# A hybrid encoder layer: differential attention moved from the branch projections into the gate projection

### What does this kernel compute?

```python
proj = u @ w_in
rw_seg, q, k, v, gate_a, gate_b = jnp.split(proj, col_split, axis=-1)
rw_seg = centred_token_shift(rw_seg, mu_prev, mu_next)
y_a = rwkv7_branch(rw_seg, ...)            # recurrence in both directions, 16 heads of 64, group norm
# y_b = diff_attention_branch(q, k, v, ...):
q, k = rope(q) * 64 ** -0.5, rope(k)       # 16 half heads of 64
lam = exp(sum(lambda_q1 * lambda_k1)) - exp(sum(lambda_q2 * lambda_k2)) + lam_init
p = softmax(einsum('bqhd,bkhd->bhqk', q, k))
amap = p[:, :, 0] - lam * p[:, :, 1]       # 8 heads, two maps each
o = einsum('bhqk,bkhd->bqhd', amap, v)     # value heads of 128
y_b = rms_norm(o, subln_g) * (1 - lam_init)
merged = sigmoid(gate_a) * (y_a @ w_branch_a) + sigmoid(gate_b) * (y_b @ w_branch_b)
h = h + rms_norm(merged @ w_out, mix_post_g)
```

### What does the change do?

Attention as a whole is executed among the 64 slots of the gate projection. Queries and keys are loaded, roped on VectorE and turned at slots 6 to 12; the eight half rounds start at slots 14, 20, 26, 32, 38, 43, 48 and 53. The z solve is spread over slots 13 to 41 (8 to 30 before), its gathers come every two slots (three before), and its products use one PSUM bank. The attention's tiles lie where the betas of the recurrence were; the betas go to DRAM during the projection before and come back behind the last half round. The heads of branch two go to DRAM and are read back during the recurrence. The projection of branch one has its slots without attention between them and uses both pairs of PSUM banks; the preparation of its first four slots moves into the recurrence. The recurrence's first product waits for one pair of PSUM banks of the gate projection, not for both. Cut to its core:

```diff
...
-IN_ROPE, IN_HEADS = 4, (2, 2, 0)
...
+                  for w, pairs in ((w_branch_a, 2), (w_branch_b, 2)))
...
+    beta_dram = scratch("beta_dram", (P, NM, T))
+    yt_dram = scratch("yt_dram", (P, 8, T))
...
+        s_z, (z, zt, ra, rb, xin, mx, su, os_, _, gst_g, yts) = room(
+            ("z", [P, C + 1, C]), ("zt", [P, HC * HC]), ("ra", [P, RW]), ("rb", [P, RW]), ("xin", [P, 4, RW]),
+            ("mx", [P, 2, 2]), ("su", [P, 2, 2]), ("os_", [P, 16]), ("z_gap", [P, 168]),
+            ("gst_g", [P, 2, NT, CW]), ("yts", [P, 4, P]))
+        qk = [xin[:, i, :].rearrange("p (n t) -> p n t", t=P) for i in range(4)]
+        kt_ = xin[:, 2:4, :].rearrange("p i (n t) -> p n i t", t=P)
+        am, ov = rb[:, 0:2 * T].rearrange("p (v t) -> p v t", v=2), rb[:, 2 * T:4 * T].rearrange("p (v i) -> p v i", v=4)
...
+        s_a, (_, pex, amt, va) = room(("a_gap", [P, QSLOTS, C]), ("pex", [P, 2, 2, T]), ("amt", [P, 4, T]),
+                                      ("va", [P, NT, RW]))
...
-        Z_FIRST, Z_LAST, ZS_AT, VZ_AT, Z12_AT, ZG_STEP = 8, 30, 36, 42, 44, 3
+        Z_FIRST, Z_LAST, ZS_AT, VZ_AT, Z12_AT, ZG_STEP = 13, 41, 46, 51, 52, 2
+        TURN_AT = (6, 8, 10, 12)
+        S_AT = (14, 20, 26, 32, 38, 43, 48, 53)
...
+            def exps(n):
+
+                if n == 0:
+                    act.wait_ge(beta_out, 16 * 4)
+                act.wait_ge(mx_ready, n + 1)
+                if n:
+                    act.wait_ge(am_ready, n)
+                for v in range(2):
+                    for s in range(2):
+                        last = nc.scalar.activation(pex[:, v, s, :], ps[:, 4 + s, v * T:(v + 1) * T], ACT.Exp, scale=0.125,
+                                                    bias=mx[:, v, s:s + 1], accum_out=su[:, v, s:s + 1])
...
             for k in range(GATE_SLOTS):
                 fill(1)
+                if k - RING in TURN_AT:
+                    turned_out(TURN_AT.index(k - RING))
+                if k == TURN_AT[0] + RING:
+                    for b in range(2):
+                        act.wait_ge(n_out[b], 32 * (NM // 2))
+                for n in range(8):
+                    if k - RING == S_AT[n] + 1:
+                        exps(n)
+                    if k - RING == S_AT[n] + T_LATE:
+                        maps_out(n)
+                    if n % 2 and k - RING == S_AT[n] + PV_LATE:
+                        squares(n // 2)
+                    if n % 2 and k - RING == S_AT[n] + HEADS_LATE:
+                        heads_out(n // 2)
                 for g in range(ZG):
...
+            heads_out(3)
             gate_out(p_gate.turns - 1, 1)
-            ahead(p_ya)
...
+                if m < RING:
+                    ahead(p_ya, [m])
...
-            fill(LEAD + IN_ROPE)
-            act.wait_ge(lam_sum, 1)
...
+            for i in range(2):
+                nc.scalar.activation(ythi[:, 4 * i:4 * i + 4, :], yt[:, 4 * i:4 * i + 4, :], ACT.Copy).then_inc(yb_hi, 1)
+                fill(1)
...
+            for k in range(slots):
+                if k == slots - 2:
+                    dve.wait_ge(z12_mm, ZG)
+                    ends(0)
+                    ends(1)
+                if k >= RING:
+                    split_lo(p_gate)(p_gate.n0 + k, 0, k // p_gate.slots, k % p_gate.slots)
+                if k in TURN_AT:
+                    i = TURN_AT.index(k)
+                    dve.wait_ge(xin_in[i], 16)
+                    rope(V, xin[:, i, :], i % NT, ra[:, :], rb[:, :], roped, i, dve)
+                for n in range(8):
+                    if k - RING == S_AT[n]:
+                        maxima(n)
+                    if k - RING == S_AT[n] + 2:
+                        maps(n)
+                    if n % 2 and k - RING == S_AT[n] + PV_LATE:
+                        head_squares(n // 2)
+                    if n % 2 and k - RING == S_AT[n] + PV_LATE + 1:
+                        norm_heads(n // 2)
+                for s in range(steps_by(k), steps_by(k + 1)):
+                    step(s)
+
...
+                if m < RING:
+                    ahead(p_ya, [m])
...
+            gn_center(NPAIR - 1)
             gn_scale(NPAIR - 2)
...
+            def yb_low(i):
+                dve.wait_ge(yb_hi, i + 1)
+                V.tensor_tensor(ytlo[:, 4 * i:4 * i + 4, :], yt[:, 4 * i:4 * i + 4, :],
+                                ythi[:, 4 * i:4 * i + 4, :].bitcast(F32), ALU.subtract).then_inc(yb_lo, 1)
...
+            def turn_qk(i):
+                pe.wait_ge(roped, 2 * i + 2)
+                if i >= 2:
+                    pe.wait_ge(qk_turned, i - 1)
+                for n in range(NPAIR):
+                    last = nc.tensor.transpose(ps[:, 4 + 2 * (i % 2) + n // 4, (n % 4) * P:(n % 4 + 1) * P],
+                                               xin[:, i, n * P:(n + 1) * P], ident)
+                last.then_inc(qk_t, 1)
...
+            def scores(n):
+
+                t, hd = n // 4, 2 * (n % 4)
+                if n == 0:
+                    pe.wait_ge(qk_turned, 4)
+                else:
+                    pe.wait_ge(ex_p, n)
+                for v in range(2):
+                    for s in range(2):
+                        r = slice(C * s, C * (s + 1))
+                        last = mm(ps[:, 4 + s, v * T:(v + 1) * T], qk[t][r, hd + v, :], kt_[r, hd + v, :, :],
+                                  start=True, stop=True)
+                last.then_inc(sc_mm, 1)
...
+            def transpose_maps(n):
+                pe.wait_ge(am_ready, n + 1)
+                if n:
+                    pe.wait_ge(amt_ready, n)
+                if n >= 2 and n % 2 == 0:
+                    pe.wait_ge(yb_out, n // 2)
+                for v in range(2):
+                    for k in range(NT):
+                        last = nc.tensor.transpose(ps[:, 6, v * T + k * P:v * T + (k + 1) * P],
+                                                   am[:, v, k * P:(k + 1) * P], ident)
+                last.then_inc(am_t, 1)
...
             fill = filler(in_steps(p_gate, from_u(p_gate, None), [], []))
             for k in range(GATE_SLOTS):
                 fill(1)
+                if k in TURN_AT:
+                    turn_qk(TURN_AT.index(k))
+                for n in range(8):
+                    if k == S_AT[n]:
+                        scores(n)
+                    if k == S_AT[n] + T_LATE:
+                        transpose_maps(n)
+                    if n % 2 and k == S_AT[n] + PV_LATE:
+                        values_by_maps(n // 2)
+                    if n % 2 and k == S_AT[n] + HEADS_LATE:
+                        transpose_heads(n // 2)
...
-            for b in range(2):
+            def gates_out(b):
...
+                if c == 0 and m in (0, 4, 8):
+                    pe.wait_ge(beta_in[m // 4], 16)
...
+            gates_out(0)
             for c in range(NC_):
                 alpha_beta(0, c)
+            gates_out(1)
...
-            fill(IN_ROPE - 1)
...
-            scores(0)
-            scores(1)
-            for g in range(4):
-                transpose_maps(2 * g)
-                if g < 3:
-                    scores(2 * g + 2)
-                transpose_maps(2 * g + 1)
-                if g:
-                    transpose_heads(g - 1)
-                if g < 3:
-                    fill(IN_HEADS[0])
-                    scores(2 * g + 3)
-                    fill(IN_HEADS[1])
-                values_by_maps(g)
-            transpose_heads(3)
...
+            fill(15)
...
+            def park(i):
+                pool.wait_ge(q_ready, 4 * i + 4)
+                pool.dma_start(beta_dram[:, 4 * i:4 * i + 4, :], beta[:, 4 * i:4 * i + 4, :]).then_inc(beta_out, 16)
...
+            load_x(0)
             pool.wait_ge(n_out[0], 32 * (NM // 2))
             pool.wait_ge(n_out[1], 32 * (NM // 2))
-            pool.wait_ge(bon_out, 16 * NPAIR)
             pool.dma_start(z[:, 0:C, :].rearrange("p c t -> p (c t)"),
                            n_dram.rearrange("h m c s t -> (h m c) (s t)")).then_inc(z_in, 16)
+            for i in range(1, 4):
+                load_x(i)
...
+            def load_z(g):
                 pool.wait_ge(slots_used, p_gate.n0 + ZS_AT + ZG_STEP * g)
                 ms = slice(NM // ZG * g, NM // ZG * (g + 1))
                 for h in range(2):
                     pool.dma_start(zs[C * h:C * (h + 1), PER_ZG * g:PER_ZG * (g + 1), :],
                                    z_dram[h, ms].rearrange("m c s t -> s (m c) t")).then_inc(zs_in[g], 16)
...
+            store_gates(range(0, 2))
+            rms(0)
+            store_gates([2])
+            store_heads(0)
+            store_gates([3])
+            rms(1)
+            store_heads(1)
...
+            load_z(0)
+            load_z(1)
+            rms(2)
+            load_z(2)
+            store_gates([5])
+            load_z(3)
+            store_heads(2)
+
+            def unpark(i, m0, m1):
+                pool.dma_start(beta[:, m0:m1, :], beta_dram[:, m0:m1, :]).then_inc(beta_in[i], 16)
+
```

(214 more changed lines are left out.)

238 lines of the change are left out of this document (80 added, 158 removed).

### What does the profiler show before the change?

One profiled execution on the slowest core, in us unless ns is written; L12 is line 12 of the kernel. 1 busy time (PEld: TensorE's weight loads), 2 busy tenths in 40 slices (PEclk: granted clock), 3 DMA queues, 4 the chain that ended last, 5 costly groups with the idle time before them and its releaser, 6 DMA issues.

```text
span 2472.6 us, 32643 instructions
## 1 busy us (share of the span) xinstructions
PE 2367.8 (96%) x12491; PEld 1938.4 (78%) x12491; DVE 1353.1 (55%) x1615; ACT 1067.9 (43%) x1417; POOL 140.7 (6%) x201
## 2 busy tenths in 40 slices
PE   8999999999998999999989976798999999999997
PEld 6888888888887777777777755687888888888886
DVE  4455444444556557988434565565555444444455
ACT  5444433444445645544442224344544443444442
POOL 1000000000001002220101130000000000000000
PEclk9999999999999999999999987899999999999999
DMA  7666666666556565667961032375666656666654
GB/s 249 188 188 192 188 191 193 192 190 187 190 188 214 174 176 165 198 204 239 281 186 55 21 101 85 121 243 164 196 188 193 187 189 194 192 192 187 191 191 136
DMA packets 227793, 444.89 MB, mean 180 GB/s; under 512 B 23132, under 2 KB 25456, under 8 KB 226272
## 3 DMA queue, kind: packets, MB, share of 16 engines
q1 hardware_dynamic: 207872, 399.82, 53.3%
q0 software_dynamic: 9696, 38.69, 4.8%
q10 hardware_dynamic: 10112, 4.83, 0.7%
HBM read 423.88 MB, written 19.40 MB: 179 GB/s over the span
## 4 chain that ended last, share of the span: by engine, by line
PE 90%; DVE 5%; DMA 2%; ACT 1%; issue 1%; POOL 0%; ACTq 0%; DVEq 0%; SPq 0%; POOLq 0%
PE ps L1464 27%; PE ps L1466 26%; PE ps L1465 26%; DVE wlo L913 1%; DMA raw<-in_w_in 1%; PE ps L1699 1%; PE ps L1511 1%; PE ps L1740 1%; PE ps L1725 1%; PE ps L1715 1%; PE ps L1700 1%; PE ps L1741 1%; PE ps L1756 1%; PE ps L1760 0%; PE ps L1489 0%
## 5 line engine op out<-in xcount | busy, mean ns | idle before, releaser
L913 DVE TENSOR_TENSOR wlo<-raw,whi 128x1024 fp32r<-128x1024 f32 (+1 forms) x760 | 929.2, 1228 | 927.2 <-ACT whi L486 925.4
L486 ACT ACTIVATE whi<-raw 128x1024 fp32r<-128x1024 f32 (+1 forms) x760 | 800.6, 1058 | 1008.2 <-PE ps L1466 946.1
L1464 PE MATMUL ps<-whi,uhi 128*128 128x512 f32 (+1 forms) x2272 | 900.5, 396 | 11.4 <-DVE ulo L1236 6.0
L1465 PE MATMUL ps<-wlo,uhi 128*128 128x512 f32 (+1 forms) x2272 | 887.9, 391 | 0.0
L1466 PE MATMUL ps<-whi,ulo 128*128 128x512 f32 (+1 forms) x2272 | 887.6, 391 | 0.0
L1464 PEld LDWEIGHTS ps<-whi,uhi 128*128 128x128 f32 x2272 | 429.9, 189 | 110.8 <-issue 12.0
L1466 PEld LDWEIGHTS ps<-whi,ulo 128*128 128x128 f32 x2272 | 429.2, 189 | 89.5
L1465 PEld LDWEIGHTS ps<-wlo,uhi 128*128 128x128 f32 x2272 | 429.9, 189 | 84.8
L1464 PE MATMUL ps<-whi,hthi 128*128 128x512 f32 x704 | 274.2, 389 | 0.0
L1466 PE MATMUL ps<-whi,htlo 128*128 128x512 f32 x704 | 273.9, 389 | 0.0
L1465 PE MATMUL ps<-wlo,hthi 128*128 128x512 f32 x704 | 273.9, 389 | 0.0
(11 more groups left out here) (268 smaller groups left out, 1501.4 us busy)
## 6 DMA issues: line engine op xcount, KB each, us to landing
raw<-in_ffn_w_gu SPq DMA_DIRECT2D x352, 512.0 KB, 3.6
raw<-in_ffn_w_down SPq DMA_DIRECT2D x176, 512.0 KB, 4.3
raw<-in_w_in SPq DMA_DIRECT2D x160, 512.0 KB, 4.1
raw<-in_w_out SPq DMA_DIRECT2D x32, 512.0 KB, 4.6
raw<-in_w_branch_a SPq DMA_DIRECT2D x16, 512.0 KB, 4.8
raw<-in_w_branch_b SPq DMA_DIRECT2D x16, 512.0 KB, 3.8
gate_dram<-gst_g POOLq DMA_DIRECT2D x8, 512.0 KB, 5.4
gbuf<-gate_dram POOLq DMA_DIRECT2D x8, 512.0 KB, 4.2
```

The lines of the kernel that those rows point to most:

```text
L486: nc.scalar.activation(whi[:, s, :, 0:p.width], raw[:, s, :, 0:p.width], ACT.Copy).then_inc(hi_ready, 1)
L913: V.tensor_tensor(wlo[:, s, :, 0:p.width], raw[:, s, :, 0:p.width], whi[:, s, :, 0:p.width].bitcast(F32), ALU.subtract).then_inc(lo_ready, 1)
L1464: mm(o, at, w_, start=(j == 0 and k == 0), stop=False)
L1465: mm(o, at, l_, start=False, stop=False)
```

### How fast was the old version?

| what | value |
|---|---|
| time, median of 3 (lowest to highest) | 2475.97 us (2475.59 to 2476.27) |
| the profiled execution: its time, its span | 2474.4 us, 2472.6 us |
| busy of TensorE, VectorE, ScalarE, GpSimd | 96%, 55%, 43%, 6% of the span |
| chain that ended last | TensorE 90%, VectorE 5%, DMA 2% |
| 1130 to 1190 us (gate projection, z solve): TensorE, VectorE busy | 60.0 and 55.3 of 60 us |
| 1190 to 1220 us (gate projection, z gathers): TensorE busy, DMA share | 28.34 of 30 us, 0.99 |
| 1280 to 1310 us (end of the gate projection): TensorE busy | 21.20 of 30 us |
| 1448 to 1502 us: TensorE busy, granted clock | 29.30 of 54 us, 0.66 |
| 1502 to 1520, 1520 to 1546, 1546 to 1576 us: granted clock | 0.93, 0.87, 0.83 |
| five attention groups on TensorE in 1430 to 1620 us, busy | 11.0 + 7.0 + 7.5 + 9.6 + 3.8 = 38.9 us |
| TensorE idle before its products with `uhi`, put down to the group norm | 6.0 us |
| the products of branch two with `ythi` and `ytlo` in that stretch, mean of one | 415, 407 and 407 ns |

### What was predicted before the run?

TensorE bounds the kernel, and the change matters only where it waits: 58 us saved (50 after the recurrence, 3 in branch two, 5 at the gate projection's end) less 40 paid leaves 18, about 2458 us, 2444 to 2474 in 8 of 10.

### Did it help?

The kernel now needs 2.6% less time.

| | median us (lowest to highest) | ratio to before, 95% interval |
|---|---|---|
| before, same runs | 2476.12 (2475.59 to 2479.21) | |
| after | 2412.34 (2408.99 to 2413.62) | 0.9739 [0.9724, 0.9753] |

The account below looks back on a forecast made before the run.

Parts of the forecast that it names:

- sixteen branch-one slots at 16 x 12 x 0.391 = 75 us: Between the last group-norm sum and branch two: of about 135 us, branch one's products need 75 us and stay.
- 6 us for the last norm: Stretch after the recurrence: some 6 us for the last head's norm stay, part of the 85 us left there.
- 4 us of low clock: Stretch after the recurrence: about 4 us of low clock stay, part of the 85 us left there.
- The price in the gate projection: Gate projection: attention costs an estimated 34 us at full clock, twenty-eight breaks in the weight stream 6; 40 us paid.
- the order at its end: End of gate projection: sigmoid, splits and decay columns ahead of the first recurrence product, mostly undone, saving about 5 us.
- Branch two got back: Branch two, at 415, 407 and 407 ns a product, regains some 3 us of clock.
- Few waits of a half round reach TensorE: Gate projection: waits are spread over slots of 4.7 us, each longer than one chain step, so few reach TensorE.
- The way to the other side: Gate projection: weights or splits late beside denser z gathers could cost 28 us, ending at 2486 us; slower had chance 0.12.

### Why was the prediction wrong?

The direction was right, and so was the place: TensorE sets the end, and it waited in the stretch after the recurrence. The time was outside the range: 18 us less were forecast, 2444 to 2474 us, and 63.8 came.

The main cause of the gain is the place of attention. Its steps go to and fro between TensorE, VectorE and ScalarE. In the projection of branch one TensorE waited for these round trips; in the gate projection slots of weights, 12 products each, lie between the steps. With attention's arithmetic left out of the old kernel, and the order of splits and gate loads around it mended, the time fell by 70.6 us; with it left out of the new kernel by 26.2 us. With the steps of a half round (two heads by 128 queries) pushed together in the new place, the maps turned one slot after the scores instead of four, the kernel took 2489.1 us, 76.8 us more than the change as made, and TensorE waited 52.9 us for maps instead of 6.3. The second cause is the second pair of PSUM banks for the sums of branch one: with one pair put back the kernel took 2434.3 us, so the pair gives 22.0 us, and all else of the change together 42.1.

**The step that failed: sixteen branch-one slots at 16 x 12 x 0.391 = 75 us.** The forecast kept that much of the stretch after the recurrence as products that can't go. 391 ns is the mean recorded duration of a product, and the records overlap. In the kernel before, in branch one at full clock, TensorE's timeline reads:

```profile
1455.71 0.39 PE L1466 MATMUL ps<-whi,ulo 128*128 128x512 f32 x1
1455.93 0.39 PE L1464 MATMUL ps<-whi,uhi 128*128 128x512 f32 x1
1456.16 0.39 PE L1465 MATMUL ps<-wlo,uhi 128*128 128x512 f32 x1
1456.39 0.39 PE L1466 MATMUL ps<-whi,ulo 128*128 128x512 f32 x1
```

Each is 0.39 us long, but they start 0.227 us apart. A slot is then 12 x 0.227 = 2.7 us, not 4.7, and sixteen are 43.6 us; the stretch after measured 44.6. This term alone is 31 of the 46 us by which the forecast fell short: it put 60 of the stretch's 135 us down to attention, its waits and the low clock, and the stretch lost 91. The kernel before held the answer in two other places. In the 200 us from 200 to 400 us it ran 896 products, 0.223 us for each; as that view gives TensorE 200 us busy, and 896 records of 0.39 us would add up to 349, its busy time counts an overlap once and is not the sum of the records. And three groups of that kernel's page together are busy for 2676 us (887.9 of them for the products of the low part), in a span of 2472.6:

```profile
L1464 PE MATMUL ps<-whi,uhi 128*128 128x512 f32 (+1 forms) x2272 | 900.5, 396 | 11.4 <-DVE ulo L1236 6.0
...
L1466 PE MATMUL ps<-whi,ulo 128*128 128x512 f32 (+1 forms) x2272 | 887.6, 391 | 0.0
```

The Trainium skill says, in Perfetto Trace Analysis, "Tensor Engine Instruction (MATMUL, LD_WEIGHTS)", that a product's record begins with its prefetch and ends at a computed time, so its length is a model. The trace agrees: 0.39 us of record at 0.227 us of spacing.

**What else was kept in the stretch: 6 us for the last norm, 4 us of low clock.** Both went to nothing. The granted clock was 1.00 from the last norm sum to branch two. Most of the wait of 6.0 us for the norm had not been the norm's own: before, VectorE's last two steps of it took 2.46 and 2.44 us instead of 0.48 and 0.42, beside GpSimd's ropes of the keys, which the change moves to VectorE and into the gate projection.

**The PSUM banks were not in the sum.** The forecast gave the second pair no term. Before, attention lay over the ends of branch one's four chunks, and none of TensorE's waits was put down to a merge of their sums. With attention moved and one pair put back TensorE paused four times for 3.7 us, and the kernel took 22 us more, so the change needed the second pair to keep its gain. What a second pair would give with attention in the old place was not run.

**The price in the gate projection, 40 us less 5 for the order at its end.** This step held roughly. TensorE's last weight product there ended its work some 35 us later than before (idle from 1326.6 instead of 1291.4), and the gap ahead of the recurrence fell from 8.0 to 1.4 us. The net price was 28.5 us against 35 forecast. Branch two got back 2.5 us where 3 were forecast.

**Few waits of a half round reach TensorE.** This held, 6.3 us for maps and 1.1 for the values, but partly by luck, as a slot is 2.7 us and not the 4.7 of the forecast: the four slots between scores and turned maps are 11 us, not 19, and there was far less room than forecast.

**The way to the other side, weights or splits late beside the z gathers, for 28 us.** It did not come about: from the gate projection to branch two TensorE has no wait for a split of a weight after the change. With attention's arithmetic left out of the new kernel a wait of 11.6 us appeared there, behind 17 us in which ScalarE waited for three late slots of weights. So attention's own products seem to give the transfers that time, and part of its price is time that would have been waited out; no run takes the two apart.

Attention's 44.4 us (70.6 less 26.2) and the 22.0 us of the banks make 66.4, 2.6 more than the 63.8 measured. The order at the end of the gate projection and the wait of 11.6 us are in these differences as well, and were not taken apart by runs of their own.

### What carries over to other kernels?

Take a pipelined engine's rate from the distance between starts, or from a count in a full stretch, never from the mean duration. A chain of short round trips was far cheaper here where a stream of other work runs, but only with enough of that work between its steps: the same change took 64 us off with four slots between scores and turned maps and added 14 with one. When work leaves a stage, look for the waits that it had covered, here the hand-over of a single pair of accumulation banks.

### What did the hardware show beside that?

VectorE was slower beside GpSimd. In the kernel before, GpSimd roped the keys from 1448.63 us on, while VectorE finished the group norm; first GpSimd's timeline, then VectorE's, the same two steps ahead of the ropes and beside them:

```profile
1456.12 2.41 POOL L462 TENSOR_TENSOR mg<-qk,kc 128x1024 f32<-128x1024 f32 x1
1458.50 2.52 POOL L463 TENSOR_TENSOR mg<-qk,kc 128x1024 f32<-128x1024 f32 x1
```

```profile
1447.55 0.48 DVE L1230 SCALAR_TENSOR_TENSOR oc<-oc,vec,bo 128x256 f32<-128x256 f32 x1
1448.07 0.42 DVE L1232 TENSOR_TENSOR oc<-oc,gg 128x256 f32<-128x256 f32 x1
...
1455.34 0.98 DVE L1228 SCALAR_TENSOR_TENSOR oc<-oc,vec,rs 128x256 f32<-128x256 f32 x1
1456.36 2.46 DVE L1230 SCALAR_TENSOR_TENSOR oc<-oc,vec,bo 128x256 f32<-128x256 f32 x1
1458.85 2.44 DVE L1232 TENSOR_TENSOR oc<-oc,gg 128x256 f32<-128x256 f32 x1
```

Two VectorE instructions of 0.48 and 0.42 us each ended only 0.3 us behind a GpSimd instruction of about 2.4 us. In the old kernel with attention's arithmetic left out, and so without these ropes, the first of them took 485 ns in the median of its eight blocks and 486 at most, and TensorE's 6.0 us wait for the norm did not occur; in the kernel after, with the ropes on VectorE, it took 489 ns at most. The Trainium skill, SBUF — State Buffer, "SBUF: two separate sides", has the two engines share a pair of ports that one instruction holds to its end, also between a VectorE instruction with two SBUF inputs and a GpSimd instruction that reads SBUF; the trace agrees in these numbers.

TensorE's clock was down after pauses of 3.66 us: with one pair of banks put back, products after the first of them began 0.42 us apart (1.2 GHz) and further on 0.23 us apart (2.4 GHz), and the mean granted clock in the 5.4 to 6 us after the three was 0.71, 0.68 and 0.54.
